# Spreading the S5 preparation (transfers, powers, bases) over a feed-forward stage

### What does this kernel compute?

```python
    h = rms_norm(x, norm_ffn_pre[l])
    f = jnp.square(jax.nn.relu(h @ w_ff1[l])) @ w_ff2[l]
    x = x + rms_norm(f, norm_ffn_post[l])
...
def s5_mixer(h, w_in, lam_re, lam_im, log_step, b_re, b_im, c_re, c_im, d_skip, w_glu):
    u = (h @ w_in).reshape(bsz, seq, SSM_GROUPS, SSM_GROUP).astype(f32)
    step = jnp.exp(log_step.astype(f32))[:, None]
    decay = jnp.exp(lr * step)
    a_re, a_im = decay * jnp.cos(li * step), decay * jnp.sin(li * step)
...
        _, _, xr, xi = lax.associative_scan(combine, (ar_seq, ai_seq, bu_re, bu_im), axis=0)
        return jnp.einsum('gkn,lgn->lgk', cr, xr) - jnp.einsum('gkn,lgn->lgk', ci, xi)
```

### What does the change do?

The seven transfers that store blank blocks of the Toeplitz matrix are issued in the delta rule, one or two after each chunk's exponential, instead of all ahead of up_a. The eight transfers that store its other blocks are issued one at a time behind the odd units of up_b, instead of all behind unit 0. On VectorE the powers start one unit earlier (behind unit 6 of up_a) and their last two doublings come behind unit 7. Of the five base squarings, two stay behind the last tile of down_a, and three come behind units 5, 8 and 11 of up_b. No instruction is dropped or added.

```diff
--- before.py
+++ after.py
@@ -1443,6 +1443,7 @@
                 silu_tiles("gate", 4, gsil, lambda s, j: (acc_free, j * 2 + (T0["gate"] + s + 1 + CREDIT)))
 
             def delta_rule():
+                blank = t_const[:, CIX["sel0"] * P:(CIX["sel0"] + 8) * P].rearrange("p (b n) -> p b n", b=NB)
                 head_norms(all_tiles(qkv, 2 * GH), 0, 1)
                 act.wait_ge(kdc_sub, 1)
                 act.activation(egc[:, :, :], gcol[:, :, 0:GH], ACT.Exp)
@@ -1453,6 +1454,10 @@
                 for c in range(NCH):
                     act.wait_ge(dmin_done, c + 1)
                     act.activation(stage[:, c % 2, :], stage[:, c % 2, :], ACT.Exp).then_inc(dec_done, 1)
+                    for r in range(2 * c, min(2 * c + 2, SUB - 1)):
+                        rows = P - GCH * (r + 1)
+                        act.dma_start(d_t[:, 0:rows, 256 * r:256 * r + 256].rearrange("b p n -> p b n"),
+                                      blank[GCH:GCH + rows]).then_inc(blank_out, 16)
                 for n in range(NCH * LEVELS):
                     act.wait_ge(x_done, n + 1)
                     if n >= NCH:
@@ -1572,11 +1577,12 @@
                         act.activation(k_lag[:, :, :, gp:2 * QB:2],
                                        ps[:, 4 + gp, :].rearrange("p (b q k) -> p b k q", b=NB, k=GCH), ACT.Copy)\
                            .then_inc(kl_copied, 1)
+                if s % 2 and s < 2 * SUB:
+                    r = s // 2
                     act.wait_ge(kl_copied, 2)
-                    for r in range(SUB):
-                        rows, ks = GCH * (r + 1), slice(256 * r, 256 * r + 256)
-                        act.dma_start(d_t[:, P - rows:P, ks].rearrange("b p n -> p b n"),
-                                      k_lag[0:rows].rearrange("p b k g -> p b (k g)")).then_inc(toep_out, 16)
+                    rows, ks = GCH * (r + 1), slice(256 * r, 256 * r + 256)
+                    act.dma_start(d_t[:, P - rows:P, ks].rearrange("b p n -> p b n"),
+                                  k_lag[0:rows].rearrange("p b k g -> p b (k g)")).then_inc(toep_out, 16)
                 if s and s % 2 == 0:
                     c_store(s // 2 - 1)
 
@@ -1596,11 +1602,6 @@
                 n = 3 * NQ + 2 * NQ * GCH
                 act.dma_start(spar[:, :], t_ssm[:, 0:n]).then_inc(spar_in, 16)
                 act.dma_start(spar_c[:, :], t_ssm[:, n:n + 2 * NQ * GCH]).then_inc(spar_in, 16)
-                blank = t_const[:, CIX["sel0"] * P:(CIX["sel0"] + 8) * P].rearrange("p (b n) -> p b n", b=NB)
-                for r in range(SUB - 1):
-                    rows = P - GCH * (r + 1)
-                    act.dma_start(d_t[:, 0:rows, 256 * r:256 * r + 256].rearrange("b p n -> p b n"),
-                                  blank[GCH:GCH + rows]).then_inc(blank_out, 16)
                 full = lambda up: lambda s, j: (val_full, j * 2 + (V0[up] + s + 1 - VF[up]))
                 value_units("up_a", 16, f_hi, full("up_a"), per=16, ahead=True, behind=s5_first)
                 units("down_a", 16, s5_second, per=16)
@@ -2192,9 +2193,9 @@
                 link(reduced_angle(f(3), f(2), 0.0, f(5), 0.0))
                 reduced_angle(f(4), f(2), 0.25, f(5), TWO_PI / 4).then_inc(prep_dve, 1)
 
-            def doubled(t, at0, scratch):
-
-                for n in (1, 2, 4):
+            def doubled(t, at0, scratch, steps):
+
+                for n in steps:
                     w = [t[:, c, at0 + n - 1, :].unsqueeze(1).to_broadcast([P, n, NQ]) for c in range(2)]
                     new, old = slice(at0 + n, at0 + 2 * n), slice(at0, at0 + n)
                     cmul(t[:, 0, new, :], t[:, 1, new, :], t[:, 0, old, :], t[:, 1, old, :], w[0], w[1],
@@ -2219,9 +2220,9 @@
                 unit_square(f(9), f(10), f(7), f(8))
                 unit_square(base8[:, 0, 0, :], base8[:, 0, 1, :], f(9), f(10))
 
-            def s5_bases():
-
-                for n in range(1, 6):
+            def s5_bases(*steps):
+
+                for n in steps:
                     unit_square(base8[:, n, 0, :], base8[:, n, 1, :], base8[:, n - 1, 0, :], base8[:, n - 1, 1, :])
 
             def s5_powers():
@@ -2235,7 +2236,7 @@
                 link(dve.memset(pw[:, 1, 0, :], 0.0))
                 tt(pw[:, 0, 1, :], f(1), f(4), ALU.mult)
                 tt(pw[:, 1, 1, :], f(1), f(3), ALU.mult)
-                doubled(pw, 1, (4, 8))
+                doubled(pw, 1, (4, 8), (1,))
 
             def s5_factor():
 
@@ -2294,8 +2295,10 @@
 
                 if s == 3:
                     s5_angles()
+                elif s == 6:
+                    s5_powers()
                 elif s == 7:
-                    s5_powers()
+                    doubled(pw, 1, (4, 8), (2, 4))
                 elif s == 8:
                     s5_factor()
                 elif s in (9, 10):
@@ -2318,7 +2321,7 @@
                 if k == 6:
                     s5_turns()
                 if k == 7:
-                    s5_bases()
+                    s5_bases(1, 2)
 
             def up_b_part(s):
 
@@ -2329,6 +2332,8 @@
                 if s % 2 == 0 and h >= 2:
                     dve.wait_ge(c_out[h % 2], 16 * (h // 2))
                 power_part(s, 1, 1, c_half)
+                if s in (5, 8, 11):
+                    s5_bases(s // 3 + 2)
 
             def turn_level(n, comps=(0, 1)):
 
```

### What did one profiled run look like?

One profiled execution on the slowest core, in us unless ns is written; L12 is line 12 of the kernel. 1 busy time (PEld: TensorE's weight loads), 2 busy tenths in 40 slices (PEclk: granted clock), 3 DMA queues, 4 the chain that ended last, 5 costly groups with the idle time before them and its releaser, 6 DMA issues. The chain is left out here.

```text
span 2486.8 us, 30436 instructions
## 1 busy us (share of the span) xinstructions
PE 2324.5 (93%) x11198; PEld 1802.1 (72%) x11198; DVE 982.6 (40%) x1403; ACT 799.4 (32%) x1226; POOL 968.1 (39%) x477
## 2 busy tenths in 40 slices
PE   6877979899998899899888999999999999999999
PEld 3647857778875678687666778887777447788887
DVE  3837524332213563666345233333036443333300
ACT  3331136322223222232314332222256443323211
POOL 3410035455442553364231445554334002455543
PEclk9978989999999999999998999999999889999999
DMA  2310011123222333443373232332221002223322
GB/s 93 97 34 1 1 54 43 60 92 99 92 89 61 122 95 114 126 138 99 128 225 140 86 97 93 98 99 94 90 91 53 18 1 59 85 93 101 102 93 92
DMA packets 69504, 214.37 MB, mean 86 GB/s; under 512 B 15536, under 2 KB 22576, under 8 KB 67376
## 3 DMA queue, kind: packets, MB, share of 16 engines
q1 hardware_dynamic: 60768, 197.30, 25.0%
q10 hardware_dynamic: 8656, 15.98, 1.8%
HBM read 196.21 MB, written 18.87 MB: 86 GB/s over the span
## 5 line engine op out<-in xcount | busy, mean ns | idle before, releaser
L1156 POOL TENSOR_TENSOR w_lo<-w_raw,w_hi 128x1024 fp32r<-128x1024 f32 (+2 forms) x299 | 766.0, 2563 | 1114.1 <-ACT w_hi L1310 1114.1
L603 PE MATMUL ps<-h_hi,w_hi 128*128 128x512 f32 x1536 | 619.8, 404 | 72.0 <-POOL w_lo L1156 35.7
L1310 ACT ACTIVATE w_hi<-w_raw 128x1024 fp32r<-128x1024 f32 (+2 forms) x299 | 329.8, 1104 | 983.2 <-PE ps L603 924.1
L603 PE MATMUL ps<-h_lo,w_hi 128*128 128x512 f32 x1536 | 605.7, 394 | 0.0
L603 PE MATMUL ps<-h_hi,w_lo 128*128 128x512 f32 x1536 | 605.7, 394 | 0.0
L603 PEld LDWEIGHTS ps<-h_hi,w_hi 128*128 128x128 f32 x1536 | 293.6, 191 | 159.9 <-issue 56.5
L603 PEld LDWEIGHTS ps<-h_lo,w_hi 128*128 128x128 f32 x1536 | 293.7, 191 | 63.6 <-issue 4.3
L603 PEld LDWEIGHTS ps<-h_hi,w_lo 128*128 128x128 f32 x1536 | 293.0, 191 | 62.5
L603 PE MATMUL ps<-e_hi,w_hi 128*128 128x512 f32 x352 | 140.6, 399 | 1.6 <-POOL w_lo L1156 1.6
L603 PE MATMUL ps<-e_hi,w_lo 128*128 128x512 f32 x352 | 140.4, 399 | 0.0
L603 PE MATMUL ps<-e_lo,w_hi 128*128 128x512 f32 x352 | 138.8, 394 | 0.0
(11 more groups left out here) (412 smaller groups left out, 3345.4 us busy)
## 6 DMA issues: line engine op xcount, KB each, us to landing
w_raw<-in_w SPq DMA_DIRECT2D x267, 512.0 KB, 3.5
w_raw<-in_w SPq DMA_DIRECT2D x32, 704.0 KB, 4.1
w_raw<-in_w SPq DMA_DIRECT2D x12, 768.0 KB, 4.3
scratch_l<-stage ACTq DMA_DIRECT2D x16, 256.0 KB, 2.3
scratch_c<-p_buf ACTq DMA_DIRECT2D x8, 512.0 KB, 2.6
l_all<-scratch_l SPq DMA_DIRECT2D x4, 1024.0 KB, 6.3
c_pow<-scratch_c SPq DMA_DIRECT2D x4, 1024.0 KB, 7.8
toep<-scratch_t SPq DMA_DIRECT2D x4, 1024.0 KB, 9.3
```

The costliest lines, as they stand in the source:

```text
L603: mm = pe.matmul(out, w[:, slot, w0 + k, 0:m], o[:, k0 + k, :], start=first and k == 0 and n == 0, stop=last and k == k_n - 1 and n == 2)
L1156: pool.tensor_tensor(w_lo[:, slot, 0:k_n, :], w_raw[:, slot, 0:k_n, :], w_hi[:, slot, 0:k_n, :], ALU.subtract).then_inc(lo_done, 1)
L1310: act.activation(w_hi[:, slot, 0:k_n, :], w_raw[:, slot, 0:k_n, :], ACT.Copy).then_inc(hi_done, 1)
```

### What were the times without the change?

| what | value |
|---|---|
| time, median of 3 launches | 2495.14 us (2493.62 to 2495.15) |
| the profiled execution: its time, its span | 2488.9 us, 2486.8 us |
| TensorE matmul busy | 2324.5 us (93%) |
| VectorE, ScalarE, GpSimd busy | 982.6, 799.4, 968.1 us |
| mean granted TensorE clock | 0.962 of full speed |
| delta rule's four ScalarE exponentials (L1455) | start 182.5 to 203.8 us; ScalarE idle before them 23.5 us in all |
| last two relu evictions of up_b on VectorE (L2136) | start 1116.40 and 1121.84 us |
| TensorE waits of the stretch 800 to 1130 us | see the rows of the section on the trace |

### Faster or slower?

New time over old: 0.9926, so faster.

The changed kernel took 2477.22 us, median of 4 launches (2470.22 to 2479.22), beside 2494.40 us (2493.62 to 2495.15) for the kernel before: ratio 0.9926, 95% interval 0.9906 to 0.9946. The ratio goes by the means and stands for 18.4 us; the two medians lie 17.2 us apart. On another chip, with 7 launches of it and 10 of the kernel before, the ratio was 0.9928 (0.9907 to 0.9950).

A forecast was written before the change was run, and what follows sets the result against it. TensorE was taken to bound the kernel, through its stalls on side work: about 18 us of waits and 7 us of clock sum to about 25 us, giving 2470 us, between 2463 and 2481.

The forecast's parts named there:

- The blank transfers ahead of up_a: Ahead of up_a: ScalarE issues seven transfers for 4.72 us before rounding; moving them removes about 4.7 us of wait.
- Their new place in the delta rule: Delta rule: ScalarE waited 23.5 us for VectorE over four exponentials, so some 1.3 us of issuing per chunk should fit.
- The transfers of up_b: In up_b: first relu some 9 us earlier, one issue per two units fits between roundings; about 10 us of idle go.
- of the 21.5 us of waits about 18 go: TensorE, 800 to 1130 us: of 12.5 us waiting for low weights and 9.0 us for relu, about 18 us go.
- the powers one unit earlier take about 4 us off VectorE's backlog: In up_a: earlier powers cut VectorE's backlog by about 4 us; some 3 us of stalls stay from back-to-back pieces.
- The clock: TensorE's granted clock of 0.95 costs 9.5 us of 191 us busy time; 7 us expected back where gaps vanish.
- The way to the other side: Spread transfers hit weight loads or delay ScalarE's delta-rule copies, a few us each: about 2502 us; chance of slower 0.02.

### Why was the prediction right, and where a step missed?

The kernel was predicted at 2470 us, 25 us less than before, in a range of 2463 to 2481 us. It took 2477.2 us, 18.4 us less by the ratio. Direction and range held; the size was forecast too large by some 7 us.

**The main cause of the gain.** ScalarE no longer issues long rows of transfers ahead of rounding weights. The stage is measured in two stretches, from the first relu of up_a to the first tile of down_a (the down projection behind it), and from the last tile of down_a to the first tile of down_b (the one behind up_b). With the two groups of transfers spread and VectorE's work left as it was, they took 211.3 us together, 16.7 us under the kernel before (228.0 us, mean of three profiles) out of the change's 18.8 us, and the time fell from 2496.9 to 2481.6 us. That was forecast rightly: TensorE waited 12.5 us for low weights before and 3.6 us after. It was the issuing that held ScalarE up, and not the traffic of the transfers against the weight loads: in the kernel before, rounding began 0.1 us after the last issue in both places, and the weights that it rounded had landed before the transfers were issued.

**The blank transfers ahead of up_a.** Forecast: about 4.7 us of wait go, and clock besides. Measured with only this part: 7.2 us less between the first and the third relu of up_a (16.85 to 9.64 us), 4.5 us of them the wait. The matmuls behind it had run at the lower clock level of 1.2 GHz, and so had those behind the 6.3 us wait of up_b. Windows of the kernel before, right behind the two waits (the third number from the end is the granted clock):

```profile
815.70:820.00 4.30, 4.30 (x10) 3.43 (x11) 0.00 (x0) 0.00 (x0) 4.30 (x3) 0.50 0.50 142
1048.50:1053.00 4.50, 4.48 (x11) 3.53 (x12) 0.00 (x0) 0.00 (x0) 4.50 (x3) 0.50 0.52 173
```

**Their new place in the delta rule.** Forecast: 1.3 us of issuing per chunk fits into ScalarE's waits. Right: two issues took 1.2 us (1.7 us behind the first exponential), ScalarE then still waited over 6 us, and the delta rule's four chunks took 22.7 us from the first to the last masked matrix, before and after.

**The transfers of up_b.** Forecast as one sum with the bases: about 10 us of idle go. The up_b stretch fell by 9.1 us with the clock's share in it, and TensorE's idle time in it by 6.9 us (11.7 to 4.8). With the eight Toeplitz transfers spread alone the stretch already fell by 8.8 us, from 116.69 to 107.93. The base squarings split alone gave 2.3 us. They don't add up, for the reason below.

**The step that failed: "of the 21.5 us of waits about 18 go".** Some 11 went: 10.8 us of the waits for low weights and for the relu, 11.2 us of TensorE's idle time over the two stretches (6.9 us in up_b, where about 10 were forecast, and 4.4 us in up_a, where 4.7 and about 4 were). The term was mis-sized because VectorE's pieces were priced by their length before and their place taken as free:

- In up_b, three of the five base squarings put between evictions (5.7, 4.4 and 4.4 us in the changed kernel; about 2.2 us each where nothing meets them, an estimate from ten instructions of 0.19 us and the gaps between them) push VectorE behind its step. From there the squaring of the relu falls into GpSimd's 2.4 us subtraction for the low weights and takes 2.39 us instead of 0.69 us, in 6 of 16 units. VectorE then needs 5.07 us of the 5.44 us a unit lasts and doesn't catch up. With the same pieces in place but one operand of that squaring taken from PSUM (which leaves the row scale out of up_b's values), no squaring was drawn out, though three started inside a subtraction. TensorE's waits in the stretch fell from 4.8 to 1.5 us, and up_b from its first to its last relu took 81.8 us instead of 85.6 us (the whole stretch 102.3 us instead of 107.6 and 106.0 us in two profiles). With the three pieces moved behind unit 15 the relus took 81.6 us and the stretch 103.4 us.
- In up_a, "the powers one unit earlier take about 4 us off VectorE's backlog" brought 1.0 us (unit 6 to unit 15: 57.84 us before, 56.89 us after, 57.81 us with the blank transfers alone). VectorE's idle 4.0 us behind unit 6 were filled, but the moved doublings took longer:

```profile
846.48 0.23 DVE L2180 TENSOR_TENSOR sm<-pw 128x64 f32<-128x64 f32 x1
846.74 1.29 DVE L2181 TENSOR_TENSOR sm<-pw 128x64 f32<-128x64 f32 x1
848.07 2.32 DVE L2182 TENSOR_TENSOR pw<-sm 128x64 f32<-128x64 f32 x1
```

These are neighbouring rows of VectorE's timeline in the changed kernel, all three the same kind of instruction on 128x64 elements in SBUF. 0.23 us is its own time; the other two met GpSimd's 1.29 us and 2.39 us subtractions, which started at 846.65 and 847.91. The two doublings took 6.7 us there and 3.5 us before. That meeting is read from the trace; no run took it away in up_a, so its share there isn't shown by experiment.

The kind of meeting could be seen before the change: in up_a of the kernel before, four of the 16 squarings took 2.04 to 2.38 us. The prediction didn't ask what the moved pieces would meet.

**The clock.** Forecast: 7 us back. The same 887 matmuls of the two stretches kept TensorE busy for 207.3 us before and 199.7 us after, 7.6 us less; in a second profile of each kernel it was 207.0 and 199.8 us. This term was right.

**The way to the other side** was that transfers among the weight loads, or behind the delta rule's exponentials, make new stalls. They didn't: TensorE waited less for low weights in the changed kernel than before. The stalls that are new came from VectorE; with its squaring out of GpSimd's way those of up_b were gone, with the same transfers in the same places.

### What carries over to other kernels?

A long run of transfer issues on an engine that also feeds the main chain can stall it for most of its length (4.5 us of wait for 4.7 us of issues, 6.3 us for 7.5 us), and the clock behind the stall comes on top; issued one or two at a time where that engine waits anyway, it cost nothing here. For side work on VectorE, look at what GpSimd does at that moment before you call idle time free: an instruction with both operands in SBUF that started inside one of GpSimd's lasted here until that had ended, and a small delay can move another instruction of the steady loop into the same trap for many units. Compare one stage by its own landmarks when the spans of two profiles can differ by a draw elsewhere, and take a second profile before you explain 2 us: the clock differs from one to the next inside the stage too.

### What did the runs show of the hardware that was not expected?

- A VectorE instruction whose own time was 0.23 us (128x64) took 2.32 us, and one of 0.69 us (128x512) took 2.39 us, beside a GpSimd subtraction of 2.4 us. With one operand in PSUM it kept to 0.69 us. One with a single tensor input in SBUF (128x32, 0.18 us) took 2.31 us.
- Issued one by one, the eight Toeplitz transfers took ScalarE 0.33 to 0.68 us each, 3.1 us in all; in a row they took 7.49 us, 0.94 us each. The seven blank transfers took about the same in a row (4.72 us) as in ones and twos (4.67 us).
- The same attention code takes 100.5 or 112.4 us by the clock that an execution is granted, in the kernel before too. This is more than half of the change's whole gain, and on one chip 27 single launches of the kernel before ranged from 2482.6 to 2502.0 us.
